# A gate's broadcast moved behind the third row of a product, and a PSUM copy moved ahead of three exponentials

## What was changed

Two independent edits. On PE the broadcast of the gate is issued behind the third row of the `down` product in place of the first, and ACT correspondingly rounds the weights that row 2 allows before it waits for that broadcast. In `decays` ACT copies what is pending, the last two heads of `rk`, out of PSUM ahead of the three exponentials and the wait for DVE before them; the copy was made before by the `come` that follows them. No instruction is added or left out, only the order is another.

```diff
@@ tensor: conv_ffn
                 for i, _ in enumerate(row_steps(f"down{l}", g_pair, KF, lambda k: V["g", "up", l, k // 2])):
-                    if i == 0:
+                    if i == 2:
                         gate_rows(f"down{l}")
                 site(f"down{l}")
@@ scalar: decays
                 round_weights(limit(end_of[f"rk{l}", 2]))
+                settle()
                 for j in range(2):
                     act.wait_ge(*V["gla_d", l, j])
@@ scalar: conv_ffn
-                round_weights(limit(group_at(f"down{l}", 0)))
+                round_weights(limit(group_at(f"down{l}", 2)))
                 gate_rows(f"down{l}")
```

## What the kernel has to compute

```python
def hybrid_layer(x, c_act, ...):
    mod = c_act @ w_ada + b_ada
    shift1, scale1, gate1, shift2, scale2, gate2 = jnp.split(mod, 6, axis=-1)
    h = modulate(rms_norm(x, norm1_g), shift1, scale1)
    (rq, rk, rv, rg, gq, gk, gv, glr, gg, fq, fk, fv, ff) = jnp.split(h @ w_in, split_points, axis=-1)
    ret = retention(heads(rq, RET_DK), heads(rk, RET_DK), heads(rv, RET_DV))   # rotary(q), rotary(k) first
    log_a = jax.nn.log_sigmoid((glr @ w_gla_a2 + b_gla_a).astype(F32)) / GLA_TAU
    gla_o = gla(heads(gq, GLA_DK), heads(gk, GLA_DK), heads(gv, GLA_DV), heads(log_a, GLA_DK))  # exp of sums of log_a
    ...
    u, g = jnp.split(h2 @ w_up, 2, axis=-1)
    u = causal_dwconv(u, w_conv, b_conv)
    y = (jax.nn.silu(u) * g) @ w_down
    x = x + (gate2[:, None, :] * y).astype(x.dtype)
```

## Where the time went without the edit

| | before |
|---|---|
| median of three runs | 2316.6 us |
| the profiled execution | 2314.18 us |
| its span | 2312.4 us |
| PE matmuls busy | 2182.7 us (94%) |
| DVE busy | 1527.1 us (66%) |
| ACT busy | 1153.6 us (50%) |
| mean granted TensorE clock | 0.98 |
| chain that ended last: PE, DVE, ACT | 75%, 14%, 5% |

### One profiled run, no edit

One profiled execution on the slowest core, in us unless ns is written; L12 is line 12 of the kernel. 1 busy time (PEld: TensorE's weight loads), 2 busy tenths in 40 slices (PEclk: granted clock), 3 DMA queues, 4 the chain that ended last, 5 costly groups with the idle time before them and its releaser, 6 DMA issues.

```text
span 2312.4 us, 37278 instructions
## 1 busy us (share of the span) xinstructions
PE 2182.7 (94%) x15122; PEld 2004.4 (87%) x15122; DVE 1527.1 (66%) x2037; ACT 1153.6 (50%) x1519; POOL 11.0 (0%) x24
## 2 busy tenths in 40 slices
PE   4799999989899999999999899999999899989998
PEld 4688999977788999989997889977997798869985
DVE  7677687775677687755565786547554875567545
ACT  3455645553554646643443755435443754545443
POOL 0000000000000000000000000000000000000000
PEclk9999999999999999999999999999999999989998
DMA  8556655663556654555544346544554321126550
GB/s 338 186 196 215 237 209 174 234 236 126 216 192 220 236 203 154 194 185 191 186 168 147 123 178 242 183 146 172 198 186 156 120 92 59 52 91 242 183 191 28
DMA packets 109914, 409.30 MB, mean 177 GB/s; under 512 B 12304, under 2 KB 12304, under 8 KB 108208
## 3 DMA queue, kind: packets, MB, share of 16 engines
q1 hardware_dynamic: 107568, 392.22, 47.8%
q0 software_dynamic: 2176, 14.71, 1.8%
HBM read 405.83 MB, written 1.05 MB: 176 GB/s over the span
## 4 chain that ended last, share of the span: by engine, by line
PE 75%; DVE 14%; ACT 5%; issue 3%; DMA 1%; DVEq 0%; ACTq 0%
PE psum L635 16%; PE psum L636 15%; PE psum L637 15%; PE psum L714 5%; PE psum L716 5%; PE psum L715 5%; DVE cut_lo L1890 3%; DVE work L1831 2%; ACT work L1286 2%; DVE work L1842 2%; ACT cut_hi L1295 2%; DVE work L1838 1%; DMA raw<-in_stream 1%; PE psum L1079 1%; DVE x_tok L1831 1%
## 5 line engine op out<-in xcount | busy, mean ns | idle before, releaser
L1890 DVE TENSOR_TENSOR cut_lo<-raw,cut_hi 128x1024 fp32r<-128x1024 f32 x649 | 780.0, 1222 | 474.3 <-ACT cut_hi L1295 473.6
L635 PE MATMUL psum<-h_hi,cut_hi 128*128 128x256 f32 x3328 | 956.7, 287 | 28.8 <-DVE h_lo L1831 20.3
L636 PE MATMUL psum<-h_lo,cut_hi 128*128 128x256 f32 x3328 | 946.1, 284 | 0.0
L637 PE MATMUL psum<-h_hi,cut_lo 128*128 128x256 f32 x3328 | 945.1, 284 | 0.0
L1295 ACT ACTIVATE cut_hi<-raw 128x1024 fp32r<-128x1024 f32 x649 | 665.8, 1053 | 475.0 <-PE psum L637 250.7
L635 PEld LDWEIGHTS psum<-h_hi,cut_hi 128*128 128x128 f32 x3328 | 642.1, 193 | 39.8 <-DVE h_lo L1831 22.3
L636 PEld LDWEIGHTS psum<-h_lo,cut_hi 128*128 128x128 f32 x3328 | 642.1, 193 | 1.6 <-issue 1.5
L637 PEld LDWEIGHTS psum<-h_hi,cut_lo 128*128 128x128 f32 x3328 | 641.4, 193 | 0.0
L714 PE MATMUL psum<-cut_hi,g_hi 128*128 128x512 f32 x656 | 260.2, 397 | 3.5 <-DVE cut_lo L1890 3.0
L715 PE MATMUL psum<-cut_lo,g_hi 128*128 128x512 f32 x656 | 258.3, 394 | 0.0
L716 PE MATMUL psum<-cut_hi,g_lo 128*128 128x512 f32 x656 | 258.3, 394 | 0.0
(11 more groups left out here) (177 smaller groups left out, 1882.9 us busy)
## 6 DMA issues: line engine op xcount, KB each, us to landing
raw<-in_stream SPq DMA_DIRECT2D x745, 512.0 KB, 4.2
work<-in_ln_rows POOLq DMA_DIRECT2D x6, 1024.0 KB, 5.1
work<-in_tab POOLq DMA_DIRECT2D x2, 1664.0 KB, 7.3
work<-in_tabc POOLq DMA_DIRECT2D x1, 1088.0 KB, 5.3
x_tok<-in_x POOLq DMA_DIRECT2D x1, 1024.0 KB, 9.9
work<-in_taba POOLq DMA_DIRECT2D x1, 1024.0 KB, 5.0
out<-x_tok SPq DMA_DIRECT2D x1, 1024.0 KB, 3.9
work<-in_c_row SPq DMA_DIRECT2D x1, 512.0 KB, 3.5
```

The source lines that it names most:

```text
L635: pe.matmul(out, hi, pair[0][:, k, :], start=first, stop=False)
L636: pe.matmul(out, hi, pair[1][:, k, :], start=False, stop=False)
L637: third = pe.matmul(out, lo, pair[0][:, k, :], start=False, stop=last)
L1890: dve.tensor_tensor(cut_lo[slot_of[n]], raw[s % RAW_SLOTS][:, :, :], cut_hi[slot_of[n]].bitcast(F32), ALU.subtract).then_inc(*LO(n))
```

## Timing with the edit

Change in run time: -0.32%.

The changed kernel takes 2308.8 us (median of seven runs, 2308.18 to 2312.5) against 2319.4 us of the kernel before in seven runs (2315.56 to 2321.15). The ratio is 0.9968, 95% interval 0.9957 to 0.998: 7.4 us less of 2316.6, between 4.6 and 10 us.

The account below looks back on a forecast made before the run. PE was taken to bound the kernel, so only its idle time and clock could give anything back. 2316.6 less 8 for the gate plus 3 for the keys' copy gave 2311.6 us, likeliest 2311.5, range 2306.5 to 2316.

Parts of the forecast that it names:

- the rows fill the wait: Layer 0's down product: rows 1 and 2, 2.8 us each, run during PE's 4.84 us wait; the broadcast follows near 492.8.
- The gate's gain of 8 us: Layer 0's down product: moving the broadcast behind row 2 returns wait, slower second broadcast and slow matmuls, about 8 us.
- 4.8 us of wait: Layer 0's gate broadcast: PE's idle time for the bank that DVE frees near 493 is returned, 4.8 us.
- 1.0 us of slow broadcast: Layer 0's gate: the slower second half of the broadcast is returned, 1.0 us.
- some 2 us of slow matmuls: Layer 0's down product: the slow matmuls behind the broadcast, at clock 0.50, are returned, some 2 us.
- layer 1's gate gives nothing: Layer 1's gate broadcast: no gain expected, since only one such wait is listed in the broadcast's rows.
- the early copy of the keys only moves the wait: Keys' rotation, both layers: PE's 7.5 us of waits join the 7.7 us for DVE's rotated keys, one stop of about 8.
- its price is the clock: Behind the merged stop PE's clock falls to half for some microseconds, costing 1 to 3 us a layer, 3 in all.
- The sum: Whole kernel: 2316.6 - 8 + 3 = 2311.6 us, likeliest 2311.5 us.
- faster by over 0.3%: Whole kernel: outcome more than 0.3% faster than before, chance 0.35.
- within 0.3%: Whole kernel: outcome within 0.3% of the time before, chance 0.61.
- both terms: Whole kernel: the moved gate broadcast saves about 8 us, and the early keys' copy costs 3 us.

## Review

### Why the prediction was right, and which term was too large

**The main cause.** TensorE's wait in the middle of the gate's broadcast, in the first layer's down product. The kernel before ran half of the broadcast, then stood 4.84 us for a PSUM bank that DVE had yet to free, and came back at half clock. With only PE's line of the change, the broadcast behind the third row in place of the first, the kernel took 2306.47 us against 2315.74, a ratio of 0.9966. That is the whole gain; from the end of the product's first row of weights (row 0) to its fourth (row 3) the changed kernel's trace shows 7.7 us in place of 14.8. The other half of the change, ACT's copy of the keys ahead of the exponentials, gains nothing and costs some 3 us.

**That the rows fill the wait: right.** The prediction let rows 1 and 2 run in the wait and put the broadcast behind them just when the bank comes free. In the trace the broadcast then runs in one piece, 16 records without a wait at 493.63 us, at a granted clock of 1.00. In both traces DVE is done with the bank 5.8 us behind the end of row 0 (492.94 - 487.10 and 493.49 - 487.66). The Trainium skill, in "TensorE: Matmul & The Clock Gate" under "Step-by-step: what each phase is for", says that matmuls stay in program order and only weight loads are pulled ahead. The trace agrees on the order: row 1's remainders were done at 485.2 us, and its matmuls stood behind the broadcast until 494.72.

**The gate's gain of 8 us: mis-sized by 0.9 us.** The steps of the sum were 4.8 us of wait, 1.0 us of slow broadcast and some 2 us of slow matmuls. Measured are 7.1 us. The 24 matmuls of rows 1 and 2 took 7.16 us before (494.72 to 501.88) and take 5.6 us at full clock, so the slow clock had cost 1.6 us of them and not 2. And row 2 now waits 0.3 us for DVE's remainders, which come 2.95 us behind the end of row 0, at 490.6 us, while row 1 takes only 2.8. The prediction had them ready, but the trace before has the same 2.95 us (488.83 + 1.22 - 487.10), and with PE's line alone the wait is 0.3 us too: it was there to be read, and is no chance. The broadcast gave back 1.1 us, as foreseen.

**That layer 1's gate gives nothing: right.** Before the change PE's waits held one at the broadcast's line, that of layer 0; after it they hold none.

```profile
PE psum L772 <- DVE work L1831: 4.8, 1, 4.8
```

**That the early copy of the keys only moves the wait: right.** The prediction said that the stop at the rotation would join the next one, since DVE's chain isn't moved by ACT's copy. PE's waits at the rotation fell from 7.5 us to none, and those at the scores rose from 7.7 to 14.3 us. With the copy alone the kernel took 2317.45 us against 2315.74, ratio 1.0012 (1.0001 to 1.0022): 2.8 us slower, between 0.2 and 5.1, where 3 us were forecast for both layers.

**That its price is the clock: right for the scores, and shown by filling the stop; layer 0 paid less than forecast.** The stop ahead of retention's scores grew from 3.3 to 7.9 us in layer 1, and the granted clock behind it was 0.50, the 1.2 GHz level. With 24 matmuls of constants in that stop, and PE's wait for the keys behind them, the kernel took 2308.74 us against 2311.15 of the changed kernel on the same chip. The scores of layer 0 then ran at 1.00, those of layer 1 at a mean of 0.71. The forecast was 1 to 3 us a layer. The way from the first scores to the last two heads' grew in this pair of traces from 5.7 to 5.9 us in layer 0, where the stop of 4.36 us had brought half clock before too, and from 4.3 to 6.6 in layer 1. Over three traces with the early copy and three without it, the means differ by 1.0 us in layer 0 and 1.7 in layer 1. The Trainium skill, in "TensorE: Matmul & The Clock Gate" under "What's actually happening", holds that the low clock is the default and that activity releases it; the traces here agree with it in that the engine fell to 0.50 behind every stop of 7.9 us.

**The sum.** Forecast were 8 less 3 us, so 5 us and 2311.5 us. The terms as measured give 7.1 less 2.7, so 4.4 us. The change was timed twice: 7.4 us (ratio 0.9968) and 3.9 us (0.9983), on both sides of that. The first is 0.32% faster, just inside "faster by over 0.3%", which had a chance of 0.35, and the second 0.17%, inside "within 0.3%", which had 0.61. The size of the first owes something to luck, as its pair of profiles shows. The spans differ by 5.4 us. TensorE reached the first transposes of the second block's input, where the two changed layers end, at 1064.5 us in place of 1066.9, only 2.4 us sooner, and the last transposes at 2266.5 in place of 2270.5. So 1.6 us arose between them and 1.4 us behind them, in code that is the same in both.

Within the changed layers the trace after has three falls of the clock that the one before has not, apart from those at the scores. The first, at 62 us, is made up for by layer 0's scores (99.28 in place of 99.09). At 560.5 to 563.5 us its granted clock is 0.50, and at 751.5 to 754.5 again, where the same work had 1.00 before; around them it takes 1.4 us longer (509.11 to 594.52, before 515.58 to 599.63) and 1.5 us longer (623.11 to 825.45, before 626.81 to 827.67). The 1.5 us stand in all five traces with the early copy and in none of the three without it, but the same stretch of layer 0 has them with the copy and without. The 1.4 us stand in four of the six traces with the moved broadcast and in neither of the two without it. Whether either belongs to the price of the change is open.

Up to the end of the two changed layers the other profiled executions without a fill, one of each kernel, agree with the signs of both terms. Against the kernel before they take 5.0 us less with the gate's half alone, 8.7 less with only PE's line, 4.1 more with the keys' copy alone, and 3.5 less with the whole change in its second trace. So the copy costs some 4 us there, of which the scores show 2.7.

Short stretches of half clock fall in other places from one execution to the next; the profile before has one at 2294 us, and the profile after has none there:

```profile
2294.00:2297.00 3.00, 3.00 (x9) 2.33 (x8) 1.38 (x2) 0.00 (x0) 0.00 (x0) 0.54 0.01 3
```

```profile
2290.00:2293.00 3.00, 3.00 (x14) 2.40 (x14) 1.39 (x2) 0.00 (x0) 0.00 (x0) 1.00 0.01 3
```

That this chance makes up the rest of the 7.4 us is argued, not shown. Nor do the times alone show that the kernel without the keys' copy is faster than the whole change: with the gate's half alone it was 2308.8 us, ratio 0.9972 (0.996 to 0.9984), and the whole change had 0.9968 and 0.9983.

### What to carry to other kernels

An engine that works in program order should have a small side task placed where its buffer is already free, not where its operand is first needed: here a broadcast of 1.7 us stood in front of ready work and cost 7.1 us. Before taking a wait away, look for the next wait on the same engine and who ends it; if that one is set by another engine's chain, the time goes there, and two short stops joined into one can cost the clock besides. When a stop of TensorE can't be taken away, work of no use in it can pay, but it has to be shorter than the stop: in stops of 7.9 us, 5.5 us of it gained 2.4 us, and 10.9 us of it lost the gain of the whole change.

### What the runs showed of the hardware

Stops of nearly the same length ended differently. Behind 3.31 us (the kernel before, layer 1) and 3.37 and 3.42 us (PE's line alone, layers 0 and 1) the scores ran at full clock, 4.3 us to the last heads'; behind 3.63 and 3.54 us (the gate's half alone, layers 0 and 1) they took 5.8 us. Every stop of 7.9 us was followed by 6.4 to 6.6 us. Filling most of a stop of 7.9 us, with 2.52 us left open, brought full clock to one layer and a mean of 0.71 to the other.

A float32 matmul of 128 by 128 by 128 counts as two records in the trace and took 0.23 us in the fills (10.88 us for 48 of them), where the product of 256 columns with rounded operands (`fp32r` parts) starts every 0.12 us.

The same program on the same chip spread from 2308.97 to 2321.88 us in 31 runs, 0.56%. A difference of 0.1% needed both the intervals and the timelines to be seen.
